# Packing four picks of 32 tokens into one 128-row gather in a decoder block on eight cores

### What does this kernel compute?

```python
def token_mixer(h, ...):            # stick-breaking attention and sparse (top 256) attention
    ...
    merged = sigmoid(gate_sb) * y_sb + sigmoid(gate_sa) * y_sa
    return merged @ w_out

def peer_ffn(h, w_query, sub_keys, expert_in, expert_out):
    q = (xt @ w_query).reshape(n_tok, 8, 2, 128)
    s = einsum('nhpd,hpkd->nhpk', q, sub_keys)
    sv, si = top_k(s, 16)                       # per half of the product key
    cand = sv[:, :, 0, :, None] + sv[:, :, 1, None, :]
    top_s, top_p = top_k(cand, 16)
    eid = ...                                   # 16 expert rows per token and head
    g = softmax(top_s)
    a = einsum('cd,chkd->chk', xc, expert_in[ec])
    act = gc * gelu(a)
    return einsum('chk,chkd->cd', act, expert_out[ec])

x = x + gate1 * rmsnorm(token_mixer(...)); h = ...; x = x + gate2 * rmsnorm(peer_ffn(h, ...))
```

### What does the change do?

The picks of the 96 later tokens are re-arranged. A tile now holds one group of 32 tokens and four of its picks, in four bands of 32 partitions, so that one gather fills 128 partitions, and a head has 12 tiles in place of 16: 96 gathers of 128 rows in place of 128 gathers of 96 rows. The token vector `h2` is spread over the four bands once for each of three groups; the diagonal becomes 128x32, and each tile's matmul writes 32 output partitions. `eid` and the gates are written band by band. `route` of the next head comes after the second tile of a head, not the fourth. Ahead of the last phase, 24 early dots stand before the attention loop and one in each step of it (16 and two before), with six row buffers in the first pass and more in the second; three of VectorE's eight ada pieces move behind the index scores; top-k rounds, fillers and several loads are re-ordered; the first pick is no longer gathered by itself.

```diff
-DOTS_AHEAD = 16
-EARLY_Y_AT = (7, 14, 20, 26, 32)
+DOTS_AHEAD = 24
+EARLY_Y_AT = (8, 16, 24, 32)
+GROUPS = OWN // EARLY - 1
+HEAD_TILES = GROUPS * PK // 4
+NTILES = PH * HEAD_TILES
...
-            ada_pieces(3, 6)
+            ada_pieces(3, 5)
             keep_sa_keys(1)
-            ada_pieces(6, DVE_PIECES)
...
             dve.wait_ge(sem("score_added"), NHEAD)
+            ada_pieces(5, DVE_PIECES)
...
             early_route(0)
+            best(3)
             early_route(1)
-            early_dots(0, DOTS_AHEAD)
+            early_dots(0, 8)
+            best(2)
+            early_dots(8, 16)
...
+            early_dots(16, DOTS_AHEAD)
...
-                early_dots(DOTS_AHEAD + 2 * n, DOTS_AHEAD + 2 * n + 2)
+                early_dots(DOTS_AHEAD + n, DOTS_AHEAD + n + 1)
...
-                for q in range(3):
-                    to, of = slice(q * EARLY, (q + 1) * EARLY), slice((q + 1) * EARLY, (q + 2) * EARLY)
-                    ins = dve.scalar_tensor_tensor(eid[to, cols], e12[of, 0, at], float(NK), e12[of, 1, at], ALU.mult, ALU.add)
+                for g in range(1, GROUPS + 1):
+                    for q in range(4):
+                        picked = lambda b: e12[own_group(g), b, first + q:first + n:4]
+                        ins = dve.scalar_tensor_tensor(of_group(eid)[own_group(q), c, first // 4:(first + n) // 4, g - 1], picked(0),
+                                                       float(NK), picked(1), ALU.mult, ALU.add)
...
-                dve.tensor_scalar(diag[j % DIAGS][here, EARLY:OWN], ident[here, here], gelus[here, j:j + 1], gates[here, j:j + 1], ALU.mult,
+                dve.tensor_scalar(diag[j % DIAGS], consts["same"][:, 0:EARLY], gelus[:, j:j + 1], gates[:, j:j + 1], ALU.mult,
                                   ALU.mult).then_inc(sem("diag_done"), 1)
...
-            for j in range(NPICK):
+            for j in range(NTILES):
...
-                in_row = rows[j % ROWBUFS][0:OWN - EARLY, 0:D]
-                dve.tensor_tensor_reduce(in_row, in_row, h2[0:OWN - EARLY, :], 1.0, 0.0, ALU.mult, ALU.add,
-                                         dots[0:OWN - EARLY, j:j + 1]).then_inc(sem("dot_done"), 1)
+                in_row = rows[j % ROWBUFS][:, 0:D]
+                dve.tensor_tensor_reduce(in_row, in_row, h2_of(1 + j % GROUPS), 1.0, 0.0, ALU.mult, ALU.add,
+                                         dots[:, j:j + 1]).then_inc(sem("dot_done"), 1)
...
-                    last = pe.matmul(bank(half), diag[j % DIAGS][0:OWN - EARLY, :],
-                                     rows[j % ROWBUFS][0:OWN - EARLY, D + half * HALF:D + (half + 1) * HALF],
-                                     start=(j == 0), stop=(j == NPICK - 1))
+                    last = pe.matmul(ps[tokens, half, :], diag[j % DIAGS], rows[j % ROWBUFS][:, D + half * HALF:D + (half + 1) * HALF],
+                                     start=(j < GROUPS), stop=(j >= NTILES - GROUPS), skip_group_check=True)
...
-                pool.indirect_dma_start(rows[j % ROWBUFS][0:OWN - EARLY, :], None, I["experts"],
-                                        bass.IndirectOffsetOnAxis(ap=eid[0:OWN - EARLY, j:j + 1], axis=0)).then_inc(
+                pool.indirect_dma_start(rows[j % ROWBUFS], None, I["experts"],
+                                        bass.IndirectOffsetOnAxis(ap=eid[:, j:j + 1], axis=0)).then_inc(
                     sem(f"row_in{j % ROWBUFS}"), 16)
```

More of the change, by code:

```diff
@@ L46 @@
 SCORES_FIRST = 2
-ROUTE_AFTER = 4
+ROUTE_AFTER = 2
 SCORES_AT = 4
@@ L207, in hybrid_block @@
         ring[1 + u // 2][:, u % 2 * 2 * D:(u % 2 + 1) * 2 * D] for u in range(4)]
-    early_rows = [ring[1 + u // 4][:, u % 4 * D:(u % 4 + 1) * D] for u in range(8)] + [hr(u * D, D) for u in range(3)]
+    early_rows = [ring[1][:, u * D:(u + 1) * D] for u in range(4)] + [hr(KC * T, D), x_own] + [
+        ring[2][:, u * D:(u + 1) * D] for u in range(4)] + [hr(u * D, D) for u in range(8)]
     last_chunk = kv(8 * D, CHUNK)
@@ L222, in hybrid_block @@
     LAST_HEADS = 6
-    diag = [hr(8 * D + u * P, P) for u in range(DIAGS)]
+    diag = [hr(8 * D + u * P, EARLY) for u in range(DIAGS)]
     dots, gelus, gates = (hr(8 * D + (DIAGS + u) * P, NPICK) for u in range(3))
@@ L256, in hybrid_block @@
     topv, es, ex = (route_tile(HPC * PK).rearrange("p (h k) -> p h k", h=HPC) for _ in range(3))
+    share = route_tile(PK)
     e12 = route_tile(2 * PK).rearrange("p (b k) -> p b k", b=2)
@@ L276, in hybrid_block @@
     h2_all = ix_room
-    e_s = causal[:, 0:HALF].rearrange("p (c r k) -> p c r k", c=EROUND, r=2)
+    e_s = lambda n: ps[:, 2 + n, 0:QUART].rearrange("p (r k) -> p r k", r=2)
+    of_group = lambda picks: picks[:, 0:NTILES].rearrange("p (h m g) -> p h m g", h=PH, m=4)
+    h2_of = lambda g: ada_row[:, (g - 1) * D:g * D]
+    own_group = lambda g: slice(g * EARLY, (g + 1) * EARLY)
     e_weights = q_room[:, 2 * D:3 * D].rearrange("p (j t) -> p j t", j=ETILES)
@@ L282, in hybrid_block @@
     in_group = lambda b, c, first, n: ps[c * EARLY:(c + 1) * EARLY, b, first:first + n]
-    g_rows = [later, x_own, own_room]
+    g_rows = [kv((5 + n) * D, D) for n in range(3)]
     slot_room = [ring[0], ring[1], ring[2], ada_room, last_chunk]
@@ L300, in early_buffer, with early_signal @@
         if t < DOTS_AHEAD:
[L301 to L304, removed]
+            return t % FIRST_BUFS
+        return LAST_FIRST_BUFS[t - DOTS_AHEAD] if t < ETILES else SECOND_BUFS[(t - ETILES) % len(SECOND_BUFS)]
+    last_use = lambda t: max(i for i in range(t) if early_buffer(i) == early_buffer(t))
+    def early_signal(t):
+        b = early_buffer(t)
+        return b if b < 16 else b - 12
+    early_row_sem = lambda t: sem(f"row_in{early_signal(t)}")
     def early_row_wait(eng, t):
-        b = early_buffer(t)
-        eng.wait_ge(sem(f"row_in{b}"), 16 * (sum(early_buffer(i) == b for i in range(t)) + 1))
-    early_uses = [sum(early_buffer(t) == b for t in range(2 * ETILES)) for b in range(ROWBUFS)]
+        eng.wait_ge(early_row_sem(t), 16 * (sum(early_signal(i) == early_signal(t) for i in range(t)) + 1))
+    early_uses = [sum(early_signal(t) == b for t in range(2 * ETILES)) for b in range(ROWBUFS)]
     def row_wait(eng, j):
@@ L817, in _, with fill @@
             early_parts()
-            sb_keys(5, 0, KC // 2)
+            filled = [0]
+            def fill(steps):
+                for _ in range(steps):
+                    unit, k = divmod(filled[0], KC)
+                    filled[0] += 1
+                    if k == 0:
+                        for of, done in (((0,), early_act("part1")), ((2,), early_dve("part3")), ((4, 5, 6), (sem("ksb_read"), unit + 2)),
+                                         ((7, 8), (sem("vsb_read"), unit - 4))):
+                            if unit in of:
+                                pe.wait_ge(*done)
+                    if unit < 3:
+                        sb_keys(5 + unit, k, k + 1)
+                    else:
+                        sb_value_tile(unit - 1, k, k + 1)
+            fill(2)
             pe.wait_ge(*early_act("gates"))
@@ L1039, in last_queries, with spread @@
                                          start=(k == 0), stop=(k == KC - 1))
-                last.then_inc(sem("last_q_done"), 1)
+                last.then_inc(sem("h2T_done"), 1)
             scores(0)
-            for half in range(2):
-                last = pe.matmul(ps[0:OWN - EARLY, half, :], ident[:, EARLY:OWN], in_halves(h2)[half], start=True, stop=True)
-            last.then_inc(sem("h2T_done"), 1)
+            def spread(g):
+                if g > 1:
+                    pe.wait_ge(sem("h2T_ready"), g + 1)
+                for half in range(2):
+                    last = pe.matmul(bank(half), consts["same"][own_group(g), :], in_halves(h2)[half][own_group(g), :], start=True, stop=True)
+                last.then_inc(sem("h2T_done"), 1)
+            spread(1)
             early_y(EARLY_Y_AT[1], EARLY_Y_AT[2])
+            spread(2)
             last_queries()
-            early_y(EARLY_Y_AT[2], EARLY_Y_AT[3])
+            spread(3)
             for c in range(1, SCORES_FIRST):
                 scores(c)
-            early_y(EARLY_Y_AT[3], EARLY_Y_AT[4])
-            pe.wait_ge(sem("h2T_ready"), 3)
-            for j in range(NPICK):
-                c, r = divmod(j + 1, HPC * PK)
+            early_y(EARLY_Y_AT[2], EARLY_Y_AT[3])
+            pe.wait_ge(sem("h2T_ready"), 3 + GROUPS)
+            for j in range(NTILES):
+                c, r = divmod(j + 1, HEAD_TILES)
                 if r == ROUTE_AFTER and c + SCORES_FIRST < NROUTE:
@@ L1172, in _ @@
                     act.copy(q_T["ix"], bank(3)).then_inc(sem("qT_ready"), 1)
-                if t >= 4:
-                    scale_half(t - 4)
+                if t >= 3:
+                    scale_half(t - 3)
             def keep_sb_keys(unit):
@@ L1203, in _ @@
             act.copy(q_T["sb"], bank(4)).then_inc(sem("qT_ready"), 1)
+            scale_half(5)
+            keep_sb_keys(2)
             scale_half(6)
```

(138 more changed lines are left out.)

108 lines of the change are left out of this document (45 added, 63 removed).

### What did one profiled run look like?

How to read it: one execution, slowest core, us unless ns; L and a number is a source line. 1 busy time by engine, 2 the same in 40 slices (tenths; PEclk the granted TensorE clock), 3 DMA queues, 4 the chain that set the end, 5 groups by cost and what they waited for, 6 DMA issues and landing times.

```text
span 975.6 us, 8304 instructions; the slowest of 8 cores (941.5 to 975.6 us)
## 1 busy us (share of the span) xinstructions
PE 716.8 (73%) x2894; PEld 361.4 (37%) x2894; DVE 553.8 (57%) x1224; ACT 209.7 (21%) x481; POOL 294.4 (30%) x272
## 2 busy tenths in 40 slices
PE   3999957995898926889585689766758575655665
PEld 3746523542344404664154333423223132212222
DVE  4546559793565665762231654748475665648444
ACT  2256224332111103651111100202010201101001
POOL 1001532360001263444134232342425344242420
PEclk9999968997999966999788675798999879797999
DMA  8998781757646785349998999999999999999993
GB/s 261 330 333 259 225 258 47 218 170 245 222 167 235 259 256 176 130 133 313 326 309 242 213 210 214 218 228 230 233 242 243 241 250 245 239 240 242 250 251 98
DMA packets 36732, 224.34 MB, mean 230 GB/s; under 512 B 5137, under 2 KB 5521, under 8 KB 19153
## 3 DMA queue, kind: packets, MB, share of 16 engines
q0 software_dynamic: 27584, 153.63, 62.5%
q1 hardware_dynamic: 9104, 70.16, 21.7%
q10 hardware_dynamic: 2, 0.02, 0.0%
HBM read 223.27 MB, written 0.52 MB: 229 GB/s over the span
## 4 chain that ended last, share of the span: by engine, by line
DMA 40%; PE 39%; DVE 12%; issue 4%; ACT 2%; POOL 1%; SPq 1%; DVEq 0%; ACTq 0%; POOLq 0%
DMA kv_room<-in_experts,eid 13%; PE ps L1060 13%; DMA ring<-in_experts,eid 8%; DMA h_room<-in_experts,eid 8%; PE ps L501 5%; DMA ada_room<-in_w_ada_rest 3%; PE ps L529 3%; PE ps L539 3%; DMA ring<-in_w_ada_cols 2%; DVE ring L1771 2%; DMA ring<-in_w_out 2%; DMA ring<-in_w_query 1%; PE ps L957 1%; PE ps L563 1%; PE ps L1010 1%
## 5 line engine op out<-in xcount | busy, mean ns | idle before, releaser
L1060 PE MATMUL ps<-kv_room,h_room 96*128 96x512 f32 x144 | 87.6, 752 | 61.6 <-DVE h_room L1902 61.6
L1060 PE MATMUL ps<-h_room 96*128 96x512 f32 x192 | 102.1, 672 | 41.7 <-DVE h_room L1902 41.7
L1060 PE MATMUL ps<-ring,h_room 96*128 96x512 f32 x176 | 92.1, 660 | 39.3 <-DVE h_room L1902 39.3
L1992 POOL DMA_INDIRECT ring<-in_experts,eid x56 | 61.9, 1105 | 185.8 <-DVE eid L1760 79.6
L1413 ACT ACTIVATE h_room<-h_room 96x1 f32<-96x1 f32 x128 | 26.0, 203 | 342.6 <-DVE h_room L1920 342.6
L1920 DVE CUSTOM_DVE_ANT_0 h_room<-h_room,pair_room 96x1024 f32<-96x1024 f32 x48 | 58.5, 1219 | 58.6 <-DMA h_room<-in_experts,eid 58.6
L1920 DVE CUSTOM_DVE_ANT_0 ring<-ring,pair_room 96x1024 f32<-96x1024 f32 x44 | 53.7, 1220 | 57.2 <-DMA ring<-in_experts,eid 57.1
L2034 POOL DMA_INDIRECT h_room<-in_experts,eid x48 | 55.7, 1161 | 87.3 <-PE ps L1060 79.6
L2034 POOL DMA_INDIRECT ring<-in_experts,eid x44 | 55.4, 1259 | 79.5 <-PE ps L1060 76.9
L1920 DVE CUSTOM_DVE_ANT_0 kv_room<-kv_room,pair_room 96x1024 f32<-96x1024 f32 x36 | 43.9, 1220 | 60.0 <-DMA kv_room<-in_experts,eid 60.0
L1060 PEld LDWEIGHTS ps<-h_room 96*128 96x128 f32 x192 | 37.7, 209 | 103.2 <-DVE h_room L1902 67.8
(11 more groups left out here) (328 smaller groups left out, 1078.5 us busy)
## 6 DMA issues: line engine op xcount, KB each, us to landing
ring<-in_w_gate SPq DMA_DIRECT2D x4, 2048.0 KB, 21.9
ada_room<-in_w_ada_rest POOLq DMA_DIRECT2D x8, 1024.0 KB, 10.0
pair_room<-in_w_ada_rest POOLq DMA_DIRECT2D x16, 512.0 KB, 6.5
ada_room<-in_w_query SPq DMA_DIRECT2D x4, 2048.0 KB, 10.1
ring<-in_w_ada_cols SPq DMA_DIRECT2D x3, 2048.0 KB, 20.9
ring<-in_w_query SPq DMA_DIRECT2D x3, 2048.0 KB
h_room<-in_xT SPq DMA_DIRECT2D x16, 256.0 KB, 16.4
ada_room<-in_w_up SPq DMA_DIRECT2D x2, 2048.0 KB, 18.3
```

The source lines that it names most:

```text
L1060: last = pe.matmul(bank(half), diag[j % DIAGS][0:OWN - EARLY, :], rows[j % ROWBUFS][0:OWN - EARLY, D + half * HALF:D + (half + 1) * HALF], ...
L1992: pool.indirect_dma_start(early_rows[early_buffer(t)], None, half_rows, bass.IndirectOffsetOnAxis(ap=eid[:, NPICK - 2 * ETILES + t:NPICK - ...
```

### How long did it take before?

| quantity | value |
|---|---|
| median of three runs | 975.79 us |
| the profiled execution, its own time | 977.39 us |
| its span on the slowest core | 975.6 us |
| spans of the eight cores | 941.5 to 975.6 us |
| TensorE busy (matmuls) | 716.8 us, 73% |
| VectorE busy | 553.8 us, 57% |
| ScalarE busy | 209.7 us, 21% |
| GpSimd busy | 294.4 us, 30% |
| moved by DMA | 224.34 MB, mean 230 GB/s |

### Faster or slower?

Faster: a run takes 15.6% less time than it did.

The kernel after takes 821.38 us (median; 819.8 to 824.34), the kernel before 975.19 us in the same comparison: a ratio of 0.8435, with a 95% interval of 0.8384 to 0.8486. In some executions of these kernels one die runs at a lower granted clock and the time is a few per cent longer; the ratios leave those out.

The account below looks back on a forecast made before the run. The prediction took the last phase to be bound by DMA, at a gather rate limited per destination partition. Phase 437 to 335 us (102 less), 6 us gained ahead of it: 976 - 102 - 6 = 868 us, range 842 to 920.

Parts of the forecast that it names:

- That DMA bounds the phase and the bytes stay: Last phase, gathers from about 526 to 963 us: 16 engines busy throughout, the same 100.7 MB moved, so all hangs on rate.
- The rate: Last phase: packed gathers into 128 partitions at 310 GB/s, in place of 225, turn 437 us into 325.
- One limit per destination partition: Last phase: gather rate limited per partition written; 225 against 313 GB/s, ratio 0.72, near 96/128; the packed gather lifts it.
- The coupling of three nearly equal limits: Last phase, per head: DMA 41 us, VectorE 38, TensorE 40; coupling costs some 10 us, so 335 us for the phase.
- The front: Ahead of the last phase: eight dots leave the attention loop, the early chain is a bit shorter; 6 us gained.
- The strongest way to the other side: Rate belongs to 8 KB packets or all cores gathering; tail keeps 437 us, front loses 10: 985 us; slower by over 0.3%: 0.05.

### Why the phase got faster than predicted

**The main cause.** The last phase was bound by gathers of 96 rows that ran at 233 GB/s on the slowest core; gathers of 128 rows run at 335 GB/s. The same 101 MB then take 300 us in place of 437, 137 of the 154 us gained. It was shown both ways: the old kernel with 128-row gathers, and a third more bytes in its last phase, took 943.96 us at 341 GB/s (a ratio to before of 0.9803); the new kernel with its gathers cut to 96 rows took 833.28 us at 233 GB/s, 12 us more for a quarter fewer bytes.

**Where the miss lies.** The forecast was 868 us, 47 more than measured. Some 25 us of it are the rate, 10 a charge for three limits that lie close together, 8 the stretch ahead of the phase and 2 the end.

**That DMA bounds the phase and the bytes stay: right.** The engines were full before (share 1.01 over 437 us) and are after (0.98 over 300 us), and 224.3 MB are moved by both.

**The rate: direction right, the term too small.** The forecast took 310 GB/s from the early gathers (313) and so 325 us. Those move rows of 4 KB, and they still go at 316 GB/s in the new kernel; the packed gathers move rows of 8 KB and go at 335 to 338, which gives the measured 300 us. That is 25 us of the miss. That the row length makes this difference is likely, but no run changed it alone. The plain loads at 356 GB/s, which the forecast also had, bracketed it from above.

**"One limit per destination partition": the mechanism was wrong, and that it gave a useful number was luck.** The forecast read from 225 against 313 GB/s that the rate goes with the number of partitions written. That fits 96 against 128 rows (0.70 measured on the slowest core, 0.75 by the rule) and nothing else. By it 64 rows would go at half of 335, 168 GB/s, wherever they lie. They went at 208 GB/s in partitions 0 to 63, at 357 to 365 in 32 to 95, and at 258 to 261 in 34 to 97 (the slowest cores; over all eight, 206 to 211, 317 to 372 and 254 to 267). What the runs show instead is two effects of place: 64 rows in partitions 0 to 63 are held to 208 GB/s, and 64 rows in partitions 34 to 97 in place of 32 to 95 lose about 28% (360 to 260). Which of them slows 96 rows, if either does, is not settled. Even halves don't help: the rate is 240 to 262 GB/s with 48 rows in each half (partitions 16 to 111), and 233 to 258 in partitions 0 to 95. That speaks against the first effect. No run shifted 96 rows by two partitions or by any other small step, so a link from the second one to them is not shown either.

The packets show how a gather is split, but not what the split costs. From 600 to 690 us, on the slowest core, there are six packets of 8 KB for each one of 4 bytes with 96 rows (2552 and 423 in 0 to 95, 2656 and 444 in 16 to 111), four with 64 rows (2385 and 594 in 32 to 95) and eight with 128 rows (3691 and 461): 16 lots to a gather in each. Lots of four went fast in one place and slowly in two, and lots of six slowly in both places tried. Which rows a lot holds is in no trace here.

**The coupling of three nearly equal limits (10 us): not paid.** VectorE was put at 38 us a head and TensorE at 40, beside 41 of DMA. Measured over eight heads in 300 us, a head took 37.5 us, with VectorE busy for 26 (18 for dots and diagonals, as forecast, and 8 for all else, where 18 to 20 were put for a route with its waits) and TensorE for 24. The forecast priced TensorE at the low clock throughout, while the granted clock was 0.89 on average, and it counted the waits of a route as if they held up the transfers; with 11 buffers they didn't (DMA share 0.98). This is 10 us of the miss; the end, 2 us shorter, had no term.

**The front: 6 us forecast, 14 measured.** The last phase is reached at 512 us in place of 526, and DMA is full from about 421 us in place of 440. The obvious candidate is summing three ada pieces behind the index scores. The scores start 18 us earlier in the new kernel, and with this move undone they start 13 us later again, but no gain is seen at the end: with it undone the kernel took 817.89 us, a ratio to before of 0.8449 against 0.8435 (the intervals leave some 10 us open). Which of the others (24 early dots ahead of the attention loop and one in each step, more row buffers, the fillers) brings the 14 us wasn't tried and stays open.

**The strongest way to the other side** (the rate belongs to 8 KB packets or to eight cores gathering at once, the tail keeps its 437 us) is refuted by the 341 GB/s of the old kernel with 128-row gathers, all eight cores at work and 8 KB rows.

### What carries over to other kernels?

When gathers fill the DMA engines, divide bytes by time for each shape of destination before counting bytes: a tile that leaves partitions empty can be slower per byte, and here even padding it with useless rows cost nothing and gained some 1 to 3% (a ratio of 0.9803 to the kernel before). Prefer destinations of 128 partitions: they took 335 to 341 GB/s in the last phase, 96 rows 222 to 262. If 64 are needed, look at the place too: 32 to 95 went at 357 to 365 GB/s, 34 to 97 at 258 to 261 and 0 to 63 at 208, while 96 rows were slow in both places tried (0 to 95 and 16 to 111). Take the rate of a new gather from one with the same row length: here 4 KB rows went at 313 to 316 GB/s and 8 KB rows at 335 to 341. Count an engine's waits against a phase only if the buffers ahead of it run out; with 11 of them the DMA share stayed at 0.98.

### What did the runs show of the hardware that was not expected?

- The DMA share is no sign of a good rate: it read 0.99 to 1.02 at 206 to 208, 233, 247 and 258 to 261 GB/s, and 0.98 at 365. A packet of 8 KB took 309 ns in the median with 128 rows, or with 64 rows in partitions 32 to 95, and 501 to 636 ns in the slow gathers, and all of that counts as busy.
- The same 64 rows of 8 KB moved at 208 GB/s into partitions 0 to 63, at 357 to 365 into 32 to 95 and at 258 to 261 into 34 to 97, on the slowest core of each run; two partitions of shift cost 28%.
- 96 rows moved at 222 to 258 GB/s into partitions 0 to 95 and at 240 to 262 into 16 to 111, by core. With 128 rows the eight cores were alike (335 to 341), and the spread of their spans fell from 34 to 18 us.
- Gathers of 4 KB rows into 128 partitions ran at 313 to 316 GB/s, of 8 KB rows at 335 to 341.
